# Dilated attention: score and value products in 64x64 tiles of TensorE, key halves in two banks

### What is the reference?

```python
DILATION_PAIRS = ((128, 1), (512, 4), (2048, 16))   # window, dilation

def _dilated_group(q, k, v, window, dil, slopes):
    # query t attends to t + j*dil for |j*dil| <= window/2
    ...
    scores = jnp.einsum('bdhnqe,bdhnke->bdhnqk', qs, kb) / math.sqrt(dh)
    ...
    scores = jnp.where(valid, scores + alibi[None, None, :, None], -jnp.inf)
    m = jnp.max(scores, axis=-1, keepdims=True)
    p = jnp.exp(scores - m)
    z = jnp.sum(p, axis=-1, keepdims=True)
    o = jnp.einsum('bdhnqk,bdhnke->bdhnqe', p, vb) / z
    return o, m + jnp.log(z)

def _dilated_attention_mixer(h, w_in, w_out):
    proj = h @ w_in                       # q, k, v of three groups, and the gate
    ...                                   # the three groups, as above
    wts = jax.nn.softmax(jnp.stack(lses, axis=-1), axis=-1)
    o = jnp.einsum('bshg,bshgd->bshd', wts, jnp.stack(outs, axis=3))
    return (o.reshape(bsz, s, A_WIDTH) * jax.nn.silu(gate)) @ w_out
```

### What was edited?

Scores: each product of a head (64 rows, 128 queries) becomes two of 64 queries, so that four tiles of 64x64 stand side by side in the array (two heads by two halves of the queries). Values: each product over 128 keys becomes two over 64 keys; the first half of the keys goes to `op`, the second to a bank of `tp`, which takes its turn as one more event ("x") among the transposes. ScalarE copies the first half (`numerators`), and VectorE then adds the second (`join_values`); in the third group the two halves belong to different queries and are written side by side, without an addition. The second group's two tiles of 192 keys are packed into three blocks of 128 columns in place of four with zeros between, so that a unit has three transposes and its values 384 columns in place of 512; the zeros are no longer written. In the third group, where half of the keys of each query are masked, only the half that counts is multiplied. Within a step the order becomes values of step d-1, scores of step d+1, transposes of v, transposes of step d. The values of the first step of a pair go to a place of their own (`first_place`) and are moved later (`first_values`). VectorE's addition into `va` moves behind the addition of the values, and the last pair's steps are reordered in the same manner.

```diff
 def score_columns(g, t):
 
-    return ((256 * t, 256), (320 * t, 192), (P * t, P))[g]
+    return ((256 * t, 256), (192 * t, 192), (P * t, P))[g]
+
+def blocks_of(g):
+
+    return (4, 3, 4)[g]
...
+        first_place = spare[:, 0:2 * P]
...
         def t_events(early=False):
             out = []
             for d in range(DUOS):
+                if d:
+                    out += [("x", d - 1)]
                 v_events = [("v", V_AT[d], 0), ("v", V_AT[d], 1)] if d in V_AT else []
                 p_events = [("p", 2 * d), ("p", 2 * d + 1)]
                 out += p_events + v_events if d == 8 and early else v_events + p_events
@@ -313,7 +320,8 @@
                     out += [("e", 0), ("e", 1)]
                 if d == 9:
 
-                    out += [("s", 0), ("s", 1)]
+                    x = ("x", DUOS - 1)
+                    out += [("s", 0), x, ("s", 1)] if early else [("s", 0), ("s", 1), x]
             return out
...
                     for t in range(nt):
                         n = n0 + t
                         k0, (c, w) = first_key(g, n), score_columns(g, t)
-                        for h in range(2):
-                            rows = slice(HD * h, HD * h + HD)
-                            last = nc.tensor.matmul(sp_[:, h, c:c + w],
-                                                    q[rows, P * n:P * n + P],
-                                                    kT[g][rows, k0:k0 + w], start=True, stop=True)
-                            if t == nt - 1:
-                                last.then_inc(s_full, 1)
+                        for part in range(2):
+                            cols = slice(HD * part, HD * part + HD)
+                            for h in range(2):
+                                rows = slice(HD * h, HD * h + HD)
+                                last = nc.tensor.matmul(sp_[cols, h, c:c + w],
+                                                        q[rows, P * n + HD * part:P * n + HD * part + HD],
+                                                        kT[g][rows, k0:k0 + w], start=True, stop=True)
+                                if t == nt - 1 and part == 1:
+                                    last.then_inc(s_full, 1)
 
                 def transpose_probs(j, u, at, par):
                     pe.wait_ge(p_ready, UNITS * j + (u + 1))
                     pe.wait_ge(t_free, T0 + at + 1)
-                    for c in range(4):
+                    for c in range(blocks_of(unit_of(u)[0])):
                         last = nc.tensor.transpose(tp[:, par, c * P:(c + 1) * P],
                                                    prob[:, u % 2, c * P:(c + 1) * P], ident[:])
                     last.then_inc(t_full, 1)
...
-                def values(j, d, at):
+                def values(j, d, at, par):
 
                     g, n0, nt = duo_of(d)
-                    pe.wait_ge(t_free, T0 + at + 3)
-                    pe.wait_ge(o_free, DUOS * j + (d + 1))
-                    if g == 1:
-                        for i in range(2):
-                            for h in range(2):
-                                c = probT[:, h, :].rearrange("p (t i c) -> p i t c", t=2, i=2)
-                                last = nc.tensor.matmul(op[HD * h:HD * h + HD, 0:2 * P],
-                                                        v[g][:, n0 + i, HD * h:HD * h + HD], c[:, i],
-                                                        start=(i == 0), stop=(i == 1))
-                        last.then_inc(o_full, 1)
-                        return
-                    for t in range(nt):
-                        n = n0 + t
-                        keys = (n, (n + 1) % 8) if g == 0 else (n,)
-                        for i, kt in enumerate(keys):
-                            c = t * len(keys) + i
-                            for h in range(2):
-                                last = nc.tensor.matmul(
-                                    op[HD * h:HD * h + HD, t * P:(t + 1) * P],
-                                    v[g][:, kt, HD * h:HD * h + HD],
-                                    probT[:, h, c * P:(c + 1) * P],
-                                    start=(i == 0), stop=(i == len(keys) - 1))
-                    last.then_inc(o_full, 1)
+                    banks = (op, tp[:, par, :])
+                    pe.wait_ge(t_free, T0 + at + 2)
+                    if j or d:
+                        pe.wait_ge(first_half_in, DUOS * j + d)
+                    if g == 0:
+                        steps = [(t * P, P, (n0 + t + i) % 8, (t * 2 + i) * P, i == 0, i == 1)
+                                 for t in range(nt) for i in range(2)]
+                        steps = [(s, s) for s in steps]
+                    elif g == 1:
+
+                        steps = [((0, 2 * P, n0 + 1, P, True, False), (0, 2 * P, n0, 0, True, False)),
+                                 ((0, P, n0, 0, False, True), (P, P, n0 + 1, 2 * P, False, True))]
+                    else:
+                        steps = [tuple((t * HD, HD, n0 + t, t * P + HD * half, True, True) for half in range(2))
+                                 for t in range(nt)]
+                    for by_half in steps:
+                        for h in range(2):
+                            for half, (o0, w, kt, c0, first, final) in enumerate(by_half):
+                                keys = slice(HD * half, HD * half + HD)
+                                last = nc.tensor.matmul(banks[half][HD * h:HD * h + HD, o0:o0 + w],
+                                                        v[g][keys, kt, HD * h:HD * h + HD],
+                                                        probT[keys, h, c0:c0 + w], start=first, stop=final)
+                    last.then_inc(t_full, 1)
...
                 def duo_values(j, d, table):
-                    values(j, d, NT * j + table[("p", 2 * d + 1)])
+                    n = table[("x", d)]
+                    values(j, d, NT * j + n, n % 2)
 
                 def stretch(j, d, table):
 
-                    if d not in V_AT:
-                        new_probs(j, d, table)
                     if d:
                         duo_values(j, d - 1, table)
-                    new_v(j, d, table)
+                    elif j:
+                        duo_values(j - 1, DUOS - 1, T_AT)
                     if d < DUOS - 1:
                         scores(j, d + 1)
-                    if d in V_AT:
-                        new_probs(j, d, table)
+                    else:
+                        scores(j + 1, 0)
+                    new_v(j, d, table)
+                    new_probs(j, d, table)
...
                 def numerators(j, d):
 
                     g, n0, nt = duo_of(d)
-                    act.wait_ge(o_full, DUOS * j + (d + 1))
-                    if d % 4 == 0:
+                    act.wait_ge(t_full, T0 + NT * j + (T_LAST if j == PAIRS - 1 else T_AT)[("x", d)] + 1)
+                    if d in (1, 4, 8):
                         act.wait_ge(num_used, 3 * j + 1 + g)
                     if d == 9:
                         act.wait_ge(n_used, KT * j + IN_NUM)
-                    if g == 0:
+                    if d == 0:
+                        dst, src = first_place, op[:, 0:2 * P]
+                    elif g == 0:
                         dst = num[:, 0, :].rearrange("p (r n i) -> p r n i", r=16, n=8)[:, :, n0:n0 + 2]
                         src = op[:, 0:2 * P].rearrange("p (n r i) -> p r n i", n=2, r=16)
                     elif g == 1:
                         dst = num[:, 1, :].rearrange("p (a r b i) -> p a r b i", a=4, r=4, b=2)[:, :, d - 4]
                         src = op[:, 0:2 * P].rearrange("p (b a i) -> p a b i", b=2, a=4)
                     else:
-                        dst, src = num[:, 2, HALF * (d - 8):HALF * (d - 7)], op
-                    put(dst, src).then_inc(o_free, 1)
+                        dst = num[:, 2, HALF * (d - 8):HALF * (d - 7)].rearrange("p (t s c) -> p s t c", t=4, s=2)[:, 0]
+                        src = op[:, 0:4 * HD].rearrange("p (t c) -> p t c", t=4)
+                    put(dst, src).then_inc(first_half_in, 1)
+
+                def first_values(j):
+
+                    act.wait_ge(t_free, T0 + NT * j + T_AT[("x", 0)] + 3)
+                    act.wait_ge(num_used, 3 * j + 1)
+                    dst = num[:, 0, :].rearrange("p (r n i) -> p r n i", r=16, n=8)[:, :, 0:2]
+                    put(dst, first_place.rearrange("p (n r i) -> p r n i", n=2, r=16)).then_inc(first_moved, 1)
...
-                def even_step(j, n, kinds, before, numerators_of, softmax_of):
-
+                def even_step(j, n, kinds, before, numerators_of, begin_of, softmax_of):
+
+                    numerators_of()
                     second_tile(j if before[1] != Q1 else j - 1, n - 1, before, 0)
-                    numerators_of()
+                    begin_of()
                     if n > 1:
                         round_form(n, 2)
                     softmax_of()
@@ -1195,16 +1219,15 @@
```

(177 more changed lines are left out.)

### Where does the old version spend its time?

The page is one execution under the profiler, slowest core; times in us unless marked ns, Lnnn a source line. Parts: engine busy times, 40 slices in busy tenths (PEclk is TensorE's granted clock), DMA queues, the critical chain, the costliest instruction groups (busy, mean ns, idle before and its releaser), DMA issues.

```text
span 2019.8 us, 30446 instructions
## 1 busy us (share of the span) xinstructions
PE 1971.7 (98%) x10759; PEld 1569.4 (78%) x10759; DVE 1331.6 (66%) x2595; ACT 1060.8 (53%) x2578; POOL 1267.8 (63%) x841
## 2 busy tenths in 40 slices
PE   7999999999999999999999999899999999999998
PEld 4888877878888788777777867687787787777887
DVE  7547566475575664756647676798598598497553
ACT  5455455555545555545555254765665675675320
POOL 0566775867768667686584445376576576586572
PEclk8999999999999999999999999999999999999999
DMA  9112232222213222123234523465365365377531
GB/s 302 46 58 59 76 94 56 79 68 76 84 55 94 75 66 79 60 74 104 56 97 163 163 104 65 150 177 161 116 178 157 120 178 157 120 198 233 174 125 42
DMA packets 117590, 229.27 MB, mean 114 GB/s; under 512 B 22464, under 2 KB 55872, under 8 KB 117440
## 3 DMA queue, kind: packets, MB, share of 16 engines
q1 hardware_dynamic: 117440, 227.32, 37.2%
HBM read 199.42 MB, written 27.86 MB: 113 GB/s over the span
## 4 chain that ended last, share of the span: by engine, by line
PE 79%; DVE 9%; issue 3%; ACT 3%; POOL 2%; DMA 2%; SPq 2%; DVEq 0%; POOLq 0%; ACTq 0%
PE pp L687 27%; PE pp_s L2542 15%; PE po L687 10%; PE sp_ L756 4%; PE tp L766 4%; PE po L840 2%; DVE stage_s L3222 2%; PE pp_s L2746 2%; PE yo_p L2746 2%; PE po L829 2%; PE st_p L2559 1%; PE st_p L2746 1%; PE fill L2746 1%; DVE vv L3143 1%; PE yo_p L2574 1%
## 5 line engine op out<-in xcount | busy, mean ns | idle before, releaser
L687 PE MATMUL pp<-h_forms_hi,w_f 128*128 128x512 f32 x1576 | 516.7, 396 | 4.1 <-DVE temps L1432 2.6
L687 PEld LDWEIGHTS pp<-h_forms_hi,w_f 128*128 128x128 f32 x1576 | 296.2, 188 | 78.4 <-issue 12.0
L687 PE MATMUL pp<-h_forms_lo,w_f 128*128 128x512 f32 x788 | 307.6, 390 | 0.0
L576 POOL TENSOR_TENSOR w_f<-w_raw,w_f 128x512 fp32r<-128x512 f32 x154 | 199.3, 1314 | 161.4 <-ACT w_f L1046 161.4
L2542 PE MATMUL pp_s<-h_hi,w_hi_s 128*128 128x512 f32 x624 | 269.5, 432 | 5.3 <-DVE stage_s L3222 2.7
L1107 ACT ACTIVATE prob<-prob,mz 128x256 f32<-128x256 f32 (+2 forms) x384 | 169.9, 444 | 157.2 <-DVE mz L1384 157.0
L2542 PE MATMUL pp_s<-h_hi,w_lo_s 128*128 128x512 f32 x624 | 245.1, 393 | 0.0
L2542 PE MATMUL pp_s<-h_lo,w_hi_s 128*128 128x512 f32 x624 | 244.3, 391 | 0.0
L576 POOL TENSOR_TENSOR w_f<-w_f_raw,w_f 128x512 fp32r<-128x512 f32 x117 | 151.2, 1292 | 95.5 <-ACT w_f L1046 95.5
L687 PE MATMUL po<-h_forms_hi,w_f 128*128 128x512 f32 x632 | 209.4, 391 | 0.0
L687 PEld LDWEIGHTS pp<-h_forms_lo,w_f 128*128 128x128 f32 x788 | 148.3, 188 | 28.5
(11 more groups left out here) (568 smaller groups left out, 4407.1 us busy)
## 6 DMA issues: line engine op xcount, KB each, us to landing
w_raw<-in_a_w SPq DMA_DIRECT2D x80, 512.0 KB, 3.6
rw<-cum_rows SPq DMA_DIRECT2D x32, 1024.0 KB, 6.1
w_raw_s<-in_b_w SPq DMA_DIRECT2D x40, 512.0 KB, 4.6
ew<-exp_rows SPq DMA_DIRECT2D x64, 256.0 KB, 7.0
v<-in_ada_w SPq DMA_DIRECT2D x48, 256.0 KB, 3.0
qk<-merge_rows SPq DMA_DIRECT2D x42, 256.0 KB, 4.3
yT_b<-trunk SPq DMA_DIRECT2D x32, 256.0 KB, 2.6
stage_s<-yT_b SPq DMA_DIRECT2D x14, 512.0 KB, 4.7
```

Source lines behind the costliest of these rows:

```text
L576: return nc.gpsimd.tensor_tensor(out, x, hi.bitcast(F32), ALU.subtract)
L687: last = nc.tensor.matmul(bank, w[:, b], h[:, b], start=b == 0 and t == 0, stop=b == KS - 1 and t == 2)
```

### How fast was the old version?

| | before |
|---|---|
| median of three runs (2020.3 to 2025.38) | 2021.14 us |
| profiled execution, its time | 2021.59 us |
| its span | 2019.8 us |
| granted clock of TensorE, mean | 0.995 |
| TensorE matmul busy | 1971.7 us (98%) |
| VectorE busy | 1331.6 us (66%) |
| ScalarE busy | 1060.8 us (53%) |
| GpSimd busy | 1267.8 us (63%) |

### Did it help?

Change in run time: +0.71%.

| | before | after |
|---|---|---|
| median | 2020.72 us (four runs) | 2035.26 us (four runs, 2032.81 to 2039.31) |
| ratio to before | | 1.0071, 95% interval 1.0045 to 1.0097 |
| span of the profiled execution | 2019.8 us | 2037.4 us |
| TensorE matmul busy | 1971.7 us (98%) | 1951.9 us (96%) |
| VectorE busy | 1331.6 us | 1336.6 us |

The account below looks back on a forecast made before the run. TensorE was taken as the bound, working 972.6 of 980 us in the attention stretch at clock 1.00. About 28 us saved, against 6 us for instructions and 5 us of new waits, gave 2004 us, range 1984 to 2027.

Parts of the forecast that it names:

- the sum of new waits: Attention steps: second transposes wait for ScalarE's copy, then VectorE's addition; scores and four transposes, about 1.5 us, barely cover; 5 us.
- 28 us less: TensorE's attention steps: 7.8 us from transposes, 8 and 4 us from values, 8 us from order; sum about 28 us.
- 6 us for more instructions: Attention steps: scores and values double their instructions for the same columns; 0.08 us a step costs 6 us.
- The transposes, at two fewer in each step of the second group: Second group, 32 steps: two of eight transposes go, each about 0.12 us, saving 7.8 us.
- The third group's values: Third group, 16 steps: half the columns, up to 8 us saved; counted 4 us for twice as many, shorter instructions.
- Order and tile shape: Values, scores, transposes: one change of shape fewer in 80 steps, about 0.1 us each, gives 8 us.
- The way to the other side that was named: Scores: four-tile passes limited by instructions, 1.5 instead of 1.09 us a step, add 33 us, about 2037 us; slower 0.19.

### Why the prediction missed: the new waits were counted at 5 us and took 38.9

**Main cause.** The changed kernel is 14.5 us slower than the kernel before (2035.26 against 2020.72 us) because TensorE now stands still inside the attention steps: 38.9 us in all, against none before, while it does about 21 us less work there (261.2 us in steps before, 279.2 after, of which 240.3 not idle). The total rises by less than the steps, in part because three waits of the last pair, 2.6 us in all, are gone. Of the idle time 26 us are 14 long waits, of 2.16 and 1.5 to 1.9 us, one of each in seven of the eight head pairs. In them the second half of the values lies in one of the two banks of the transposes until VectorE adds it, and VectorE does row operations of 1.0 to 1.6 us for the next modulation first, three in one step of the pair and two in another. With nothing changed but the place of four of these eight operations the kernel took 2005.23 us, 30.0 us less, and the waits for the addition fell from 22.3 to 0.3 us between 170 and 1150 us. The same move in the kernel before changed nothing (ratio 1.0002, interval 0.9992 to 1.0011): the operations cost time only together with the held bank.

**The step that failed** was the sum of new waits. The prediction saw the sequence (ScalarE copies, VectorE adds, then the bank is free) and took 5 us for it, from a row in which ScalarE began 0.05 us behind the values and needed 0.38 us. It set about 1.5 us of scores and four transposes against the sequence; in the second group these are 0.76 us of scores and three transposes of 0.11, 1.1 us. For the sequence alone the 5 us were about the size: with the row operations moved, 24 steps of the second group still take 0.82 us for six transposes in place of 0.63, 4.5 us in all, as the second unit's have to wait for the addition and start 0.15 us behind its end. What it did not ask is what stands ahead of the copy and of the addition in the queues of their engines. The trace of the kernel before answers that, in the timeline around the step whose values began at 832.50 us:

```profile
831.23 2.95 DVE L1517 SCALAR_TENSOR_TENSOR spare<-v,cond,spare 128x512 f32<-128x512 f32 x2
834.10 0.68 DVE L1454 TENSOR_TENSOR po<-po,temps 128x512 f32<-128x512 f32 x1
...
836.22 0.41 ACT L1046 ACTIVATE num<-po 128x256 f32<-128x256 f32 x1
```

VectorE was taken until 834.78, 2.28 us from the start of the values, and ScalarE copied the values only at 836.22. This held up nothing: TensorE had no idle time in these steps. In the new order values and scores of this step take about 1.7 us, so a bank that waits for VectorE comes late even before the addition is made. The step behind the three row operations, 4.4 us at a time, is later still and cost 2.16 us a pair.

A second wait was put at nothing. In the kernel before the scores stood between the transposes of v and those of the probabilities. The new order has the two behind each other, so the second wait for VectorE's copy of the first, 0.3 to 0.6 us at a time: 7.3 us between 170 and 1150 us. The move of the row operations did not take them away (7.8 us with it).

**The work taken from TensorE: near in sum, by other parts.** The prediction had 28 us less and 6 us for more instructions, 22 net; the time in steps that is not idle fell by 20.9 us. Added up from start to start, the values take 20 us less and the scores 7 us less. The transposes, at two fewer in each step of the second group, were to give 7.8 us and take 1.5 us more, the short waits above among it. The turn from projection products into a step takes 5 us more, as a step now begins with a change of shape.

Twice the instructions for the same columns were put down as a cost of 6 us. No run shows this cost: passes of scores start 0.109 us apart on four tiles of 64x64, and 0.112 us apart on two of 64x128. The third group's values were counted at half their possible gain of 8 us, for fear of their short instructions; they take 0.52 us a step in place of 1.02, all of it.

With the row operations moved the kernel took 2005.23 us, beside a forecast of 2004. That is near in part by chance: it still idles 13.2 us in the steps, where 5 us of waits were counted; the 6 us for instructions did not come; and in the last pair, whose steps were reordered as well, the three waits of 0.9 us are gone, a gain that was not counted.

**Order and tile shape: right in direction, the price too low.** About 0.1 us for each change of shape was read from the kernel before. Putting the scores back to two tiles of 64x128, between values and transposes in other shapes, adds one change to a step. In an undisturbed step it cost two times 0.11 us, ahead of the first and of the second pass of the scores, and the kernel with the row operations moved took 2014.53 us with it, 9.3 us more. The Trainium skill says in "TensorEngine Tiling (Array Packing)", Key Properties: "Changing tiling mode (not just tile) drains the TensorE". The trace agrees, with about 0.2 us for this change. In the steps that also transpose v, moreover, the new order saves two changes, and the prediction counted one.

**The way to the other side that was named was the wrong one.** The prediction named one way to a slower kernel: four-tile passes limited by instructions, scores at 1.5 us a step, and 2037 us. The measured 2035.26 us lies near that figure by chance: scores of the third group took 0.98 us, less than the 1.09 before.

**A second cost, small.** Behind two of the waits of 2.16 us the granted clock fell:

```profile
687.00:692.00 5.00, 2.84 (x42) 1.85 (x40) 4.77 (x6) 1.60 (x3) 4.67 (x3) 1.00 0.40 115
692.00:697.00 5.00, 5.00 (x18) 3.97 (x16) 2.40 (x11) 2.63 (x10) 1.65 (x2) 0.66 0.12 44
```

In columns of busy time by engine, the granted clock is the third number from the end: 1.00, then 0.66. In the middle of that stretch single products started 0.42 us apart in place of 0.227, the lower of the two levels (1.2 GHz). The half of a projection unit with this dip had 12.4 us of products where others have 10.8; with another dip (12.1 us) that is about 3 us in the profiled execution. The other waits of the same length had no dip.

**Left over.** With the row operations moved TensorE still idles 13.2 us in the steps, mostly in those that transpose v and the probabilities into the same two banks one behind the other, and loses the 4.5 us of short waits for the addition. Whether these can go was not tried.

### What carries over to other kernels?

When a change gives a buffer a new holder, follow the queue of the engine that will release it, not only the length of the releasing operation: work that was harmless there (2.95 us in a row in this trace) becomes a wait of the busiest engine as soon as a buffer with two places hangs on what comes behind it. The test is cheap: move that work alone, once in the changed kernel and once in the old one. And on a TensorE that is busy 98%, take a saving as won only when each wait that ends inside the saved time has been timed from the trace. Time it from start to start: a wait of 0.2 us, 24 times over, stood in no list of waits here.

### What did the runs show of the hardware?

Four 64x64 tiles were not limited by their instructions. The third group's values are products of 64 columns in f32, each of which stands in the trace as two passes with a weight load each. Four passes, one on each tile, started every 58 ns, so 15 ns for each pass:

```profile
866.41 0.22 PE L852 MATMUL po<-probT,v 64*64 64x64 f32 x1
866.42 0.22 PE L852 MATMUL tp<-probT,v 64*64 64x64 f32 x1
866.43 0.22 PE L852 MATMUL po<-probT,v 64*64 64x64 f32 x1
866.43 0.22 PE L852 MATMUL tp<-probT,v 64*64 64x64 f32 x1
866.47 0.22 PE L852 MATMUL po<-probT,v 64*64 64x64 f32 x1
```

The four start within 0.02 us, and the next four 0.06 us after the first; in passes of 128 columns (values of the first group) it is 0.11 us for four. So the time goes with the columns, down to 64 of them.

A change of tile shape, from values on 64x64 to scores on 64x128, cost about 0.2 us, half of it ahead of the first pass of the scores and half ahead of the second (0.20 and 0.21 us from start to start, where 0.09 and 0.11 stand without the change).
